# Transposing the rows of x by DMA instead of TensorE, from the third tile on, in a fused pooling and gated-linear-attention layer

**Profiler page.** The page is one execution under the profiler, slowest core; times in us unless marked ns, Lnnn a source line. Parts: engine busy times, 40 slices in busy tenths (PEclk is TensorE's granted clock), DMA queues, the critical chain, the costliest instruction groups (busy, mean ns, idle before and its releaser), DMA issues.

```text
span 1419.0 us, 20967 instructions; the slowest of 8 cores (1408.9 to 1419.0 us)
## 1 busy us (share of the span) xinstructions
PE 1247.3 (88%) x6532; PEld 607.2 (43%) x6532; DVE 733.6 (52%) x1043; ACT 514.1 (36%) x1034; POOL 251.3 (18%) x314
## 2 busy tenths in 40 slices
PE   0394578499999999999999999999999999999995
PEld 0241344244544444544454444444454445444442
DVE  2531377544573538454663447353845466444634
ACT  1042133114542445215441554244531554154421
POOL 2333436251110102010110111010200011010001
PEclk9997689799999999999999999999999999999998
DMA  7999988966435553546454633555454645453441
GB/s 181 304 291 304 315 278 252 311 227 238 154 129 201 186 202 140 202 139 223 149 208 148 232 136 138 208 193 181 162 180 148 237 149 192 160 187 115 151 176 60
DMA packets 68809, 276.21 MB, mean 195 GB/s; under 512 B 12064, under 2 KB 13152, under 8 KB 47200
## 3 DMA queue, kind: packets, MB, share of 16 engines
q1 hardware_dynamic: 54960, 236.47, 48.9%
q0 software_dynamic: 8656, 37.85, 6.7%
q10 hardware_dynamic: 5088, 0.54, 0.4%
HBM read 237.20 MB, written 37.75 MB: 194 GB/s over the span
## 4 chain that ended last, share of the span: by engine, by line
PE 68%; DVE 11%; DMA 9%; issue 6%; ACT 2%; ACTq 2%; POOL 2%; DVEq 0%; POOLq 0%; SPq 0%
PE ps L352 48%; PE ps L362 14%; DMA arena<-w_in 5%; DVE arena L713 3%; DVE arena L730 2%; DMA arena<-w_ada 2%; ACTq L502 2%; DMA arena<-w_pool_group 1%; ACT arena L560 1%; PE ps L383 1%; DVE arena L685 1%; POOL arena L829 1%; PE ps L443 1%; PE ps L429 1%; PE ps L428 1%
## 5 line engine op out<-in xcount | busy, mean ns | idle before, releaser
L352 PE MATMUL ps<-arena 128*128 128x512 bf16 x4096 | 908.9, 381 | 9.9 <-DVE arena L675 5.7
L352 PEld LDWEIGHTS ps<-arena 128*128 128x128 bf16 x4096 | 398.2, 98 | 476.3 <-issue 21.4
L362 PE MATMUL ps<-arena 128*128 128x512 bf16 x1024 | 229.3, 381 | 5.5 <-DVE arena L765 5.5
L789 POOL TENSOR_SCALAR arena<-arena 128x1 f32<-128x1 f32 (+1 forms) x96 | 33.4, 348 | 934.8 <-ACT arena L553 361.7
L362 PEld LDWEIGHTS ps<-arena 128*128 128x128 bf16 x1024 | 99.3, 98 | 132.6 <-issue 17.5
L581 ACT ACTIVATE arena<-ps 128x512 bf16<-128x512 f32 x128 | 74.0, 598 | 202.0 <-PE ps L352 201.9
L762 DVE TENSOR_TENSOR arena<-ps,arena 128x512 f32<-128x512 f32 x64 | 44.3, 692 | 132.9 <-PE ps L352 132.2
L518 ACT ACTIVATE arena<-arena 128x1024 bf16<-128x1024 f32 x32 | 33.7, 1053 | 188.5 <-DVE arena L771 188.5
L713 DVE TENSOR_TENSOR_SCAN arena<-arena 128x512 f32<-128x512 f32 x64 | 82.2, 1326 | 38.0 <-ACT arena L570 35.4
L790 POOL TENSOR_TENSOR arena<-arena 128x1 f32<-128x1 f32 (+1 forms) x96 | 86.3, 899 | 14.2
L829 POOL CAST arena<-arena 128x2048 bf16<-128x2048 f32 x32 | 63.9, 2004 | 81.2 <-DMA arena<-w_in 64.6
(11 more groups left out here) (97 smaller groups left out, 1021.4 us busy)
## 6 DMA issues: line engine op xcount, KB each, us to landing
arena<-wscr SPq DMA_DIRECT2D x140, 1024.0 KB, 5.6
arena<-x SPq DMA_DIRECT2D x64, 512.0 KB, 8.0
arena<-w_in SPq DMA_DIRECT2D x28, 1024.0 KB, 16.8
wscr<-arena POOLq DMA_DIRECT2D x20, 1024.0 KB, 9.7
y<-arena POOLq DMA_DIRECT2D x32, 512.0 KB, 7.7
arena<-w_ada SPq DMA_DIRECT2D x12, 1024.0 KB, 16.2
arena<-w_pool_out SPq DMA_DIRECT2D x4, 1024.0 KB, 15.2
arena<-w_gla_out SPq DMA_DIRECT2D x4, 1024.0 KB, 12.7
```

Source lines behind the costliest of these rows:

```text
L352: ins = eng.matmul(pb, lhsT=w[:, k, c0:c0 + 128], rhs=moving[:, k, :], start=(k == 0), stop=(k == 7))
L362: ins = eng.matmul(pb, lhsT=src[:, k, cs], rhs=w[:, k, :], start=(k == 0), stop=(k == 7))
```

**Starting point.**

| what | value |
|---|---|
| time, median of 3 runs | 1427.27 us (1425.88 to 1576.96) |
| the profiled execution: its own time, and its span on the slowest core | 1420.49 us, 1419.0 us |
| spans of the 8 cores | 1408.9 to 1419.0 us |
| busy over the span: TensorE matmul, VectorE, ScalarE, GpSimd | 1247.3, 733.6, 514.1, 251.3 us |
| one tile in the middle (519 to 690 us): TensorE, VectorE, ScalarE busy | 167.61, 91.90, 70.91 us of 171.00 |
| the same tile: granted clock of TensorE, DMA share, DMA rate | 1.00, 0.49, 176 GB/s |
| L383, the transposes in that tile: TensorE's idle time before them | 0.3 us behind VectorE L685, 0.8 us issue |

**Task.**

```python
def hybrid_layer(x, c, g_norm, w_ada, b_ada, w_in, ...):
    mod = jax.nn.silu(c) @ w_ada + b_ada
    shift, scale, gate = jnp.split(mod, 3, axis=-1)
    h = rmsnorm(x, g_norm) * (1.0 + scale[:, None]) + shift[:, None]
    z = h @ w_in
    (pv, pg, q, k, v, gg, a_low, mg_pool, mg_gla) = jnp.split(z, SPLIT_POINTS, axis=-1)
    # y_pool: multi-scale causal pooling of pv, mixed by group, gated by silu(pg)
    # y_gla: chunked gated linear attention of q, k, v, decays from a_low, gated by silu(gg)
    merged = (jax.nn.sigmoid(mg_pool) * (y_pool @ w_pool_out)
              + jax.nn.sigmoid(mg_gla) * (y_gla @ w_gla_out))
    return x + gate[:, None] * (merged @ w_out)
# the final output is rmsnorm(h, g_final)
```

**Change tried.** For the tiles from the third on, the stage `xT` becomes `XMOD`. SyncE waits for each group's `hn` and issues a transposing DMA from `hn` straight into `hT`, in the queue that also carries the loads of weights and x. VectorE waits for all four transfers of the tile and then scales and shifts `hT` in place. TensorE has no part in it, and the two PSUM banks are not used for it. The first two tiles keep the transposes on TensorE.

```diff
@@ -142,7 +142,7 @@
             if more and s == 2 and i in (3, 4, 6, 7):
-                out.append((ti + 1, "xT", {3: 0, 4: 1, 6: 2, 7: 3}[i]))
+                out.append((ti + 1, "XMOD" if ti else "xT", {3: 0, 4: 1, 6: 2, 7: 3}[i]))
@@ -266,6 +266,7 @@
+        hT_in = [sem("hT%d_in" % i) for i in range(4)]
@@ -597,8 +598,10 @@
             def x_norm(ti, s):
                 i = ti * NSUB + s
                 eng.wait_ge(xrs_done, i + 1)
-                if ti:
+                if ti in (1, 2):
                     eng.wait_ge(mm["xT"], 4 * ti)
+                elif ti:
+                    eng.wait_ge(hT_in[s], 16 * (ti - 2))
@@ -649,6 +652,13 @@
+                elif kind == "XMOD":
+                    if j == 0:
+                        for s in range(NSUB):
+                            eng.wait_ge(hT_in[s], 16 * (ti - 1))
+                    for k in (2 * j, 2 * j + 1):
+                        eng.tensor_scalar(out=hT[ti % 2][:, k, :], in0=hT[ti % 2][:, k, :], scalar1=g1_col[:, k:k + 1], scalar2=shift_col[:, k:k + 1],
                                           op0=ALU.mult, op1=ALU.add).then_inc(taken["xT"], 1)
@@ -923,6 +933,7 @@
             for ti, kind, j in ORDER:
+                i = ti * NSUB + j
@@ -930,6 +941,9 @@
+                if kind == "XNORM" and ti > 1:
+                    eng.wait_ge(hn_done, i + 1)
+                    eng.dma_start_transpose(out=hT[ti % 2][:, :, j * 128:(j + 1) * 128], in_=hn[j]).then_inc(hT_in[j], 16)
```

More of the change, by code:

```diff
@@ L651, in _ @@
                         eng.tensor_scalar(out=hT[ti % 2][:, k, :], in0=pb[:, kk, :], scalar1=g1_col[:, k:k + 1], scalar2=shift_col[:, k:k + 1],
+                                          op0=ALU.mult, op1=ALU.add).then_inc(taken["xT"], 1)
+                elif kind == "XMOD":
[4 more added lines that the diff above has]
+                        eng.tensor_scalar(out=hT[ti % 2][:, k, :], in0=hT[ti % 2][:, k, :], scalar1=g1_col[:, k:k + 1], scalar2=shift_col[:, k:k + 1],
                                           op0=ALU.mult, op1=ALU.add).then_inc(taken["xT"], 1)
```

**After the run.** The kernel now needs 1.0% less time.

The changed kernel takes 1408.86 us (median of 4 runs, 1406.17 to 1411.16), the kernel before 1426.58 us (median of 4). The ratio is 0.9899, with a 95% interval of 0.9880 to 0.9917: by the ratio it is faster by 14.4 us (interval about 12 to 17), or 1.0%, where the two medians, of few runs, lie 17.7 us apart. (Some groups of runs hold one or two disturbed executions, of 1443 to 1638 us, which the medians count and the ratios leave out.) The profiled execution took 1406.17 us, with spans of 1398.8 to 1404.6 us on the eight cores, at granted clocks of 0.966 to 0.970 (0.967 to 0.972 before). The rows of before are of core 2 and those of after of core 1, the slowest in each profile; a tile of before on core 1 (437.56 to 592.01 us) takes 154.45 us too.

The account below looks back on a forecast made before the run. The prediction took TensorE to bound the steady tiles; removing 1.96 us of transposes in each of six tiles gives 1426.5 - 11.8 = about 1415 us, with nothing counted for VectorE or the transfers; range 1406 to 1442.

Parts of the forecast that it names:

- TensorE bounds the tiles: Steady tiles: TensorE busy 167.61 of 171.00 us, with the transposes of x between projection matmuls that follow without a gap.
- The size, 11.8 us: TensorE's path: four stages of eight transposes, 1.96 us per tile, removed from six of the eight tiles, 11.8 us.
- 0.3 us of waiting for the bank: First transpose stage's wait for its PSUM bank: may go too, 0.3 us, not in the sum.
- VectorE's shorter operations: Eight scale-and-shift operations, now from SBUF: may get shorter than about 1.0 us a pair; counted as nothing since VectorE idles there.
- the open term: Four 256 KB transposing transfers per tile on the weight-load queue: each lands in at most 8.0 us; VectorE may stall a microsecond.
- The way to the other side: Transposing transfers at 20 us each land some 14 us past TensorE's slack: about 1500 us; slower by over 2% given 0.23.
- The slack for it: After the scale and shift at 568.31, TensorE's next products that VectorE must take (wpo) come only at 578.80.

**Why the prediction was right.**

The forecast was 1415 us (1406 to 1442), from 11.8 us less work on TensorE; measured were 1408.86 us, 1.0% faster, so within the 2% that had been given a chance of 0.74. The main cause is the forecast one: the change takes 32 transposes a tile out of TensorE's own order, in a stretch where TensorE is what everything waits for. They cost 1.77 us a tile, and 0.48 us of waiting for a PSUM bank went with them: 2.25 us in each of six tiles, 13.5 us, where the ratio to the kernel before gives 14.4 us (interval about 12 to 17).

- **TensorE bounds the tiles, so its time counts in full.** Forecast, and shown: with the transposes put back on TensorE and nobody reading them, the tile went from 152.20 back to 154.45 us and the time to 1423.06 us, a ratio of 0.9994 to the kernel before.
- **The size, 11.8 us.** The forecast was 1.96 us a tile, from four pieces of the chain of waits, with 0.3 us of waiting for the bank named but left out of the sum. Two small errors partly cancelled, which was luck. The transposes were put 0.19 us too high: the first piece, of 0.61 us, ends at 568.21, but the next matmul starts at 568.04. The tail of one matmul overlaps the next, and from start to start the four stages take 1.77 us. The larger error is the wait, put at nothing. The profile shows 0.32 us of idle time before the first transpose, counted from the modelled end of the matmul before. (The 0.8 us of "issue" beside it in the table of the kernel before belong to the weight loads, which overlap matmuls.) Counted by starts, the wait is 0.48 us: a stage of eight matmuls takes 1.73 us from start to start (10.36 us for six of them in the kernel after), so with four of them from 560.21 on the next work was due at 567.12, and it came at 567.60. With the transposes put back in a later place, where the bank had long been free, the tile took 153.97 us, which parts the two sizes: 1.77 and 0.48. Of the 6 us between 1415 and 1408.86, this error in the gain explains about 1.7. Most of the rest probably lies in the starting point: the forecast took 1426.5 us for the kernel before, and its later group of 18 runs has a median of 1422.49 us.
- **VectorE's shorter operations count for nothing.** Forecast, and shown: with TensorE's transposes put back, VectorE kept the 1.36 us a tile that it had saved, and the tile was as long as before. In the stretch that the change acts on, VectorE is busy 12.59 of 21.70 us.
- **The price was read from the pieces of the transposes, and not from all that the chain puts down to the wait.** That was right. Before, the chain runs through VectorE and ScalarE from 539.5 to 567.6 us, because the first transpose waited 0.3 us for VectorE; after, it does so only from 536.5 to 546.4 us. The chain so moved some 18 us to TensorE, and the tile gained 2.25. TensorE was busy 26.42 of the 28.08 us before. A chain says what was last, not by how much.
- **The transfer was the open term, and lands early.** It was bounded by the 8.0 us of a plain load of twice the size, to land at about 569.2, with a microsecond of stall on VectorE. It takes 2.8 us (median) and so lands about 3.9 us before VectorE comes to it. With the 24 transfers left out, the tile took 152.20 us, as with them.
- **The way to the other side, a transposing transfer of 20 us, did not come.** No row gave the 20 us. The slack for it was read from the wrong row as well: the forecast took VectorE's next products from TensorE to be due at 578.80, but VectorE takes the transposed `o` out of PSUM earlier, between the scale and shift operations:

```profile
572.73 0.69 DVE L691 TENSOR_TENSOR arena<-ps,arena 128x1024 bf16<-128x1024 bf16 x1 [1.24 <-PE ps L443]
```

In the kernel after, that operation comes at 568.35 (L701) and the next projection at 573.53 (L746), so a transfer that lands later than the first of these would hold VectorE up. Since the transfers land at about 561, nothing hung on this; how late they could land before TensorE waits was not tried.

**What to carry to other kernels.**

Where TensorE is full and its instructions follow each other without a gap, the worth of moving work off it is read from the starts of its instructions: from the start of each moved stage to the start of the next matmul, plus the wait that stood before the first. Durations say too much, since their tail overlaps the next matmul (1.96 us by the pieces, 1.77 measured), and idle time says too little, since it is counted from the end of that tail (0.32 us shown, 0.48 measured). A slower engine, or a queue, may do the moved work at no cost if its result lands before the consumer comes to it: here 2.8 us had to fit into the 6.8 us between the last norm and the scale and shift. A wait that only comes from where a stage stands can be had back by moving the stage: 0.48 us a tile in the later place, with all the transposes kept (but unread). A larger wait of the same kind is still there: in the second group TensorE stands idle 1.34 us before it transposes `o`, until VectorE has normalised `o`, in the kernel before (549.38 us) and after (546.37 us). No run moved that stage.

**What the runs showed of the hardware that was not expected.**

A transposing transfer of a 128 x 1024 bf16 tile between places of SBUF keeps SyncE's queue for 1.22 us (at most 2.24) and lands 2.8 us after its issue (medians; at most 4.5 us in 24), with weights of 1 MB loading through the same queue. The page counts 25,344 more packets under 512 bytes than before (37,408 against 12,064), 1,056 for each transfer, and the loads of weights still land in 5.8 us (5.6 before).

The Trainium skill, in "VectorE: DVE Perf Modes" (The three transpose paths, and Rules for kernel authors), gives 390 ns to TensorE and 1309 ns to the DMA for 128 x 128 in bf16 and advises TensorE where PSUM will do as the destination. By that rule TensorE would have kept these transposes, since VectorE has to scale and shift them in any case and can take them from PSUM; here moving them gains 2.25 us a tile. The profile gives 219 ns to one transpose on TensorE, and most of that overlaps its neighbours: from start to start one takes only about 55 ns (0.44 us for eight). The transfer, of eight times 128 x 128, lands in 2.8 us; no run times one of 128 x 128 alone. So TensorE is much the faster of the two, and still the DMA's way is the faster kernel, because its time is hidden and TensorE's is not.

The scale and shift of 128 x 512 bf16 takes VectorE 410 ns from SBUF to SBUF, where it took 539 ns from PSUM in the same trace (in the first two tiles; count, then us in all and mean ns, then idle before):

```profile
L661 DVE TENSOR_SCALAR arena<-arena 128x512 bf16<-128x512 bf16 x48 | 16.5, 410 | 0.0
...
L654 DVE TENSOR_SCALAR arena<-ps,arena 128x512 bf16<-128x512 bf16 x16 | 7.8, 539 | 5.8 <-PE ps L384 5.8
```
